# A hybrid layer's depthwise convolution by 16 channels and 8 phases, its layer norm's sums on GpSimd, on 8 cores

## What was changed

There are now 64 groups of 16 channels by 8 phases with 5 shifts each, taken two at a time as 32 pairs. A pair has 10 matmuls of 128 columns and 10 of 16. The sample tails move to a tile of their own, `Ut`, and the taps to an input of their own, loaded to bf16. GpSimd adds each pair into two fp32 tiles (`sums`), and TensorE applies the matrix of ones once, in fp32 (SG). Two gate groups are taken out of the stretch and put behind the last pair, with SG between them. The DMAs that fill U and bring the result back are 8 for each 128 channels where there were 4, with rows half as long.

```diff
-NG, PH, NQ = 32, 4, 9
-MP, MS = TP // PH, LS // PH
-V_ONES, V_MASK, V_B, V_LNG, V_LNB, V_W = 0, 128, 160, 192, 224, 256
-NCONV = 256 + NG * NQ * PH
+NG, PH, NQ = 64, 8, 5
+GC, NPAIR = P // PH, NG // 2
+MP = TP // PH
+MN = MP + NSEQ
+V_ONES, V_MASK, V_B, V_LNG, V_LNB = 0, 128, 144, 208, 272
+NCONV = 336
+NTAPS = NG * NQ * PH
 NCONST = 400 + T + P
 
...
-    stail_d = din("stail", (NG, P, 8 * NSEQ))
+    stail_d = din("stail", (P, NG * 4 * NSEQ))
     cvc_d = din("cvc", (P, NCONV))
+    taps_d = din("taps", (P, NTAPS))
     shg_d = din("shgrn", (2, NSEQ, P, 4 * P))
     wt_d = din("wt", (NT_IN, P, KC * P))
...
-    for g in range(NG):
+    for g in range(NPAIR):
         after(len(dense) + 1, "ST", g)
-        if g + 2 < NG:
+        if g + 2 < NPAIR:
             after(len(dense), "WB", g + 2)
         put("CV", g)
-        if g % 4 != 1:
+        if g % 4 != 1 and g not in (12, 20):
             h, b = g_left.pop(0)
             before(len(dense) + 1, "GE", h, b)
             put("G", h, b)
...
             c = g // 4
             before(len(dense) + 2, "KE", c)
             put("K", c)
+    for i in range(2):
+        h, b = g_left.pop(0)
+        before(len(dense) + 1, "GE", h, b)
+        put("G", h, b)
+        if i == 0:
+            put("SG")
     put("LF")
 
     n0 = len(dense)
-    for g in range(NG):
+    for g in range(NPAIR):
         n = n0 + 1 + int(0.74 * g)
...
-    U = rv.at("U", (P, NG, 160 + TAIL // PH + MP), BF16)
+    U = rv.at("U", (P, NG, NSEQ + TAIL // PH + MP), BF16)
+    Ut = rv.at("Ut", (P, NG, 4 * NSEQ), BF16)
+    uph = [rv.at("uph%d" % i, (P, PH, NSEQ + TAIL // PH + MP), BF16) for i in range(2)]
...
-    sqc = [rv.at("sqc%d" % i, (P, MP + 32), BF16) for i in range(2)]
+    sqc = [rv.at("sqc%d" % i, (P, 2, MN), F32) for i in range(2)]
+    sums = [Region(lo, lo + 1.125).at("sums%d" % i, (P, 2, MN), F32) for i, lo in enumerate((176.5, 52.5))]
...
-                e.wait_ge(u_in[g // 4 % 2], 64 * (g // 8 + 1))
+                e.wait_ge(u_in[g // 4 % 2], 128 * (g // 8 + 1))
                 w = lambda q: Wq[g % 3][:, q, :, :].rearrange("p c r -> p (c r)")
-                group(out[:, 0:MP], [(w(q), U[:, g, 160 + q:160 + q + MP]) for q in range(NQ)])
-                group(out[:, MP:MP + 32], [(w(q), U[:, g, 16 * q:16 * q + 32]) for q in range(NQ)]).then_inc(d_pe, 1)
+                for u in range(2):
+                    gg, c0 = 2 * g + u, MN * u
+                    group(out[:, c0:c0 + MP], [(w(NQ * u + q), U[:, gg, NSEQ + q:NSEQ + q + MP]) for q in range(NQ)])
+                    xs_ = [Ut[:, gg, NSEQ * q:NSEQ * (q + 1)] for q in range(4)] + [U[:, gg, 0:NSEQ]]
+                    ins = group(out[:, c0 + MP:c0 + MN], [(w(NQ * u + q), xs_[q]) for q in range(NQ)])
+                ins.then_inc(d_pe, 1)
             elif kind == "ST":
                 g = s[1]
-                if g == 0:
-                    e.wait_ge(N_dve, 18)
-                    e.wait_ge(m_dve, 34)
-                    e.wait_ge(cvi_dve, 1)
-                e.wait_ge(cv_act, 2 * g + 2)
-                e.matmul(out=st1[:, 0:MP + 32], lhsT=bones, rhs=dcb[:, g, :], start=(g == 0), stop=(g == NG - 1))
-                e.matmul(out=st2[:, 0:MP + 32], lhsT=bones, rhs=sqc[g % 2], start=(g == 0), stop=(g == NG - 1)).then_inc(st_pe, 1)
+                pass
+            elif kind == "SG":
+                ones8 = cvc[:, V_ONES:V_ONES + P]
+                e.wait_ge(N_dve, 18)
+                e.wait_ge(m_dve, 34)
+                e.wait_ge(cvc_in, 16)
+                e.wait_ge(st_pool, 2 * NPAIR)
+                e.matmul(out=st1[:, 0:2 * MN], lhsT=ones8, rhs=sums[0].rearrange("p u m -> p (u m)"), start=True, stop=True)
+                e.matmul(out=st2[:, 0:2 * MN], lhsT=ones8, rhs=sums[1].rearrange("p u m -> p (u m)"), start=True, stop=True).then_inc(st_pe, 1)
...
-                bias = cvc[:, V_B + g:V_B + g + 1]
                 e.wait_ge(d_pe, d_no[s] + 1)
                 if g == 0:
                     e.wait_ge(cvc_in, 16)
                     e.wait_ge(mt_pe, 4)
                 if g >= 2:
-                    e.wait_ge(st_pe, g - 1)
-                e.activation(out=dcb[:, g, :], in_=dps[bank_of[d_no[s]]][:, 0:MP + 32], func=AF.Identity, bias=bias).then_inc(cv_act, 1)
-                e.activation(out=sqc[g % 2], in_=dps[bank_of[d_no[s]]][:, 0:MP + 32], func=AF.Square, bias=bias).then_inc(cv_act, 1)
+                    e.wait_ge(st_pool, 2 * (g - 1))
+                for u in range(2):
+                    gg, ps = 2 * g + u, dps[bank_of[d_no[s]]][:, MN * u:MN * (u + 1)]
+                    bias = cvc[:, V_B + gg:V_B + gg + 1]
+                    e.activation(out=dcb[:, gg, :], in_=ps, func=AF.Identity, bias=bias)
+                    ins = e.activation(out=sqc[g % 2][:, u, :], in_=ps, func=AF.Square, bias=bias)
+                ins.then_inc(cv_act, 1)
             elif kind == "LF":
-                e.wait_ge(lf_dve, 3)
+                e.wait_ge(lf_dve, 5)
                 e.activation(out=rstd, in_=msq, func=AF.Ln, bias=EPS).then_inc(lf_act, 1)
...
                 if n == 0:
-                    e.wait_ge(u_in[0], 256)
-                    e.wait_ge(u_in[1], 256)
+                    e.wait_ge(u_in[0], 512)
+                    e.wait_ge(u_in[1], 512)
...
-                m0 = 32 + 96 * b
+                m0 = NSEQ + 48 * b
...
-                    for mm in range(MS):
-                        src = ufp_s[:, c, :].rearrange("p (q m s) -> p q m s", m=MS, s=PH)[:, :, mm, :]
-                        ins = e.tensor_copy(out=row[:, :, 16 * mm:16 * mm + 16].rearrange("p s q -> p q s"), in_=src)
-                    ins.then_inc(gu_dve, 1)
+                    e.tensor_copy(out=row[:, :, 0:NSEQ].rearrange("p s q -> p q s"), in_=ufp_s[:, c, :].rearrange("p (q s) -> p q s", s=PH)).then_inc(gu_dve, 1)
...
-                wv = cvc[:, V_W + g * NQ * PH:V_W + (g + 1) * NQ * PH].rearrange("p (q r) -> p q r", r=PH)
-                mk = cvc[:, V_MASK:V_MASK + 32]
-                e.tensor_tensor(out=Wq[g % 3], in0=wv.unsqueeze(2).to_broadcast([P, NQ, 32, PH]), in1=mk.unsqueeze(1).unsqueeze(3).to_broadcast([P, NQ, 32, PH]), op=ALU.mult).then_inc(wb_dve, 1)
+                wv = taps[:, 2 * g * NQ * PH:2 * (g + 1) * NQ * PH].rearrange("p (q r) -> p q r", r=PH)
+                e.tensor_tensor(out=Wq[g % 3], in0=wv.unsqueeze(2).to_broadcast([P, 2 * NQ, GC, PH]), in1=mkb.unsqueeze(1).unsqueeze(3).to_broadcast([P, 2 * NQ, GC, PH]), op=ALU.mult).then_inc(wb_dve, 1)
...
-                e.wait_ge(st_pe, NG)
-                e.tensor_scalar(out=mu, in0=st1[:, 0:MP + 32], scalar1=1.0 / 1024, scalar2=None, op0=ALU.mult).then_inc(lf_dve, 1)
+                e.wait_ge(st_pe, 1)
+                e.tensor_scalar(out=mu, in0=st1[:, 0:MN], scalar1=1.0 / 1024, scalar2=None, op0=ALU.mult).then_inc(lf_dve, 1)
                 e.wait_ge(lf_dve, 1)
+                e.scalar_tensor_tensor(out=mu, in0=st1[:, MN:2 * MN], scalar=1.0 / 1024, in1=mu, op0=ALU.mult, op1=ALU.add).then_inc(lf_dve, 1)
+                e.wait_ge(lf_dve, 2)
                 e.tensor_tensor(out=msq, in0=mu, in1=mu, op=ALU.mult).then_inc(lf_dve, 1)
-                e.wait_ge(lf_dve, 2)
-                e.scalar_tensor_tensor(out=msq, in0=st2[:, 0:MP + 32], scalar=1.0 / 1024, in1=msq, op0=ALU.mult, op1=ALU.subtract).then_inc(lf_dve, 1)
+                e.wait_ge(lf_dve, 3)
+                e.scalar_tensor_tensor(out=msq, in0=st2[:, 0:MN], scalar=1.0 / 1024, in1=msq, op0=ALU.mult, op1=ALU.subtract).then_inc(lf_dve, 1)
+                e.wait_ge(lf_dve, 4)
+                e.scalar_tensor_tensor(out=msq, in0=st2[:, MN:2 * MN], scalar=1.0 / 1024, in1=msq, op0=ALU.mult, op1=ALU.add).then_inc(lf_dve, 1)
             elif kind == "LN":
                 g = s[1]
                 if g >= 2:
                     e.wait_ge(ln_act, g - 1)
-                e.tensor_tensor(out=xh[g % 2], in0=dcb[:, g, :], in1=mu, op=ALU.subtract).then_inc(ln_dve, 1)
+                e.tensor_tensor(out=xh[g % 2], in0=dcb[:, 2 * g:2 * g + 2, :], in1=mu.unsqueeze(1).to_broadcast([P, 2, MN]), op=ALU.subtract).then_inc(ln_dve, 1)
                 e.wait_ge(lf_act, 2)
                 e.wait_ge(ln_dve, 2 * g + 1)
-                e.tensor_tensor(out=xh[g % 2], in0=xh[g % 2], in1=rstd, op=ALU.mult).then_inc(ln_dve, 1)
+                e.tensor_tensor(out=xh[g % 2], in0=xh[g % 2], in1=rstd.unsqueeze(1).to_broadcast([P, 2, MN]), op=ALU.mult).then_inc(ln_dve, 1)
             elif kind == "AM":
                 c = s[1]
...
-                    e.dma_start(out=U[:, :, 0:8 * NSEQ], in_=stail_d.rearrange("g p x -> p g x")).then_inc(u_tail, 16)
+                    e.dma_start(out=Ut, in_=stail_d.rearrange("p (g x) -> p g x", g=NG)).then_inc(u_tail, 16)
+            elif kind == "ST":
+                g = s[1]
+                e.wait_ge(cv_act, g + 1)
+                pair = dcb[:, 2 * g:2 * g + 2, :]
+                if g == 0:
+                    for s_ in S0f_out:
+                        e.wait_ge(s_, 128)
```

(68 more changed lines are left out.)

23 lines of the change are left out of this document (12 added, 11 removed).

## The program it belongs to

```python
def causal_dwconv(u, tail, w, b):
    up = jnp.concatenate([tail, u], axis=1)
    y = lax.conv_general_dilated(up, w[:, None, :], window_strides=(1,), padding='VALID',
                                 dimension_numbers=('NWC', 'WIO', 'NWC'), feature_group_count=D_CONV)
    return y + b, up[:, -CONV_TAIL:]
...
    u = c_val * jax.nn.sigmoid(c_glu)
    dc, new_tail = causal_dwconv(u, conv_tail, conv_w, conv_b)
    a = jax.nn.silu(layernorm(dc, ln_conv_g, ln_conv_b)) * jax.nn.silu(c_silu)
    pA = a @ w_conv_out
...
    merged = gt[:, :, 0] * pA + gt[:, :, 1] * pB + gt[:, :, 2] * pC
    return merged @ w_out, new_tail, S_new.astype(S0.dtype)
```

## Where the time went without the edit

| | us |
|---|---|
| three timed runs, median | 1615.99 |
| lowest and highest | 1605.04, 1772.73 |
| the profiled execution, device time | 1612.99 |
| its span on the slowest core (core 7) | 1611.4 |
| spans of all cores | 1592.3 to 1611.4 |
| TensorE matmul busy | 1550.6 (96%) |
| VectorE busy | 617.7 (38%) |
| ScalarE busy | 561.9 (35%) |
| GpSimd busy | 204.5 (13%) |

### Profiler output for the unedited kernel

One profiled execution on the slowest core, in us unless ns is written; L12 is line 12 of the kernel. 1 busy time (PEld: TensorE's weight loads), 2 busy tenths in 40 slices (PEclk: granted clock), 3 DMA queues, 4 the chain that ended last, 5 costly groups with the idle time before them and its releaser, 6 DMA issues.

```text
span 1611.4 us, 29767 instructions; the slowest of 8 cores (1592.3 to 1611.4 us)
## 1 busy us (share of the span) xinstructions
PE 1550.6 (96%) x10436; PEld 912.4 (57%) x10436; DVE 617.7 (38%) x1072; ACT 561.9 (35%) x1163; POOL 204.5 (13%) x319
## 2 busy tenths in 40 slices
PE   3899999999999989999999999999999999999997
PEld 2555555566555657765555566666666666665443
DVE  2665433664442445545244432222222222222253
ACT  3555655674545345544133311111111111111222
POOL 0001000451441101111110000001010100101000
PEclk9999999999999999999999999999999999999999
DMA  8933531567787967879788343434343343536772
GB/s 213 269 90 55 90 66 32 136 132 146 154 166 164 191 113 133 144 133 178 145 149 141 52 112 61 78 60 75 63 71 68 63 76 60 98 66 130 158 247 93
DMA packets 69244, 188.18 MB, mean 117 GB/s; under 512 B 12368, under 2 KB 22864, under 8 KB 64336
## 3 DMA queue, kind: packets, MB, share of 16 engines
q0 software_dynamic: 39824, 118.51, 44.8%
q1 hardware_dynamic: 29280, 67.79, 13.2%
HBM read 278.86 MB, written 22.54 MB: 187 GB/s over the span
## 4 chain that ended last, share of the span: by engine, by line
PE 83%; DMA 10%; ACT 2%; DVE 2%; issue 2%; SPq 1%; POOL 0%; DVEq 0%; ACTq 0%; POOLq 0%
PE dps L660 79%; DMA hgrn_s<-S0f 4%; DMA wu<-wt 1%; DMA xr<-x 1%; DMA U<-uph 1%; DMA xt<-xprev 1%; DMA xt<-x 1%; ACT xs L964 1%; PE asc L660 0%; PE aav L660 0%; SPq L1664 0%; DMA S0f<-shgrn 0%; PE sav L660 0%; DVE xs L1243 0%; PE ssc L820 0%
## 5 line engine op out<-in xcount | busy, mean ns | idle before, releaser
L660 PE MATMUL dps<-hT,wu 128*128 128x384 bf16 (+2 forms) x5376 | 925.5, 327 | 1.4 <-DVE qT L1300 0.9
L660 PEld LDWEIGHTS dps<-hT,wu 128*128 128x128 bf16 x5376 | 515.7, 98 | 350.2 <-issue 9.8
L1161 ACT ACTIVATE gt<-dps,cols 128x384 f32<-128x384 f32 x144 | 83.7, 581 | 464.4 <-PE dps L660 464.4
L1578 POOL DMA_DIRECT2D wu<-wt x136 | 74.0, 545 | 960.0 <-PE dps L660 833.9
L1505 DVE SCALAR_TENSOR_TENSOR tt<-gt,dps 128x384 f32<-128x384 f32 x96 | 53.3, 555 | 262.6 <-PE dps L660 262.6
L660 PE MATMUL dps<-wu,merged 128*128 128x512 bf16 x576 | 126.3, 383 | 2.0 <-DVE xr L1514 2.0
L660 PEld LDWEIGHTS dps<-wu,merged 128*128 128x128 bf16 x576 | 56.7, 99 | 71.4 <-issue 4.7
L1503 DVE SCALAR_TENSOR_TENSOR acc<-gt,dps 128x384 f32<-128x384 f32 x48 | 26.6, 555 | 145.7 <-PE dps L660 145.7
L660 PE MATMUL dps<-wu,hT 128*128 128x512 bf16 x288 | 68.4, 393 | 4.3 <-DVE hT L1261 2.1
L660 PE MATMUL dps<-ob,wu 128*128 128x384 bf16 x384 | 70.3, 326 | 0.0
L660 PE MATMUL dps<-aconv,wu 128*128 128x384 bf16 x384 | 70.3, 326 | 0.0
(11 more groups left out here) (197 smaller groups left out, 1562.3 us busy)
## 6 DMA issues: line engine op xcount, KB each, us to landing
wu<-wt POOLq DMA_DIRECT2D x136, 512.0 KB, 6.5
wu<-w_proj POOLq DMA_DIRECT2D x48, 256.0 KB, 5.6
xt<-x SPq DMA_DIRECT2D x9, 1024.0 KB, 8.2
xr<-x SPq DMA_DIRECT2D x9, 1024.0 KB, 8.9
xt<-xprev SPq DMA_DIRECT2D x8, 1024.0 KB, 7.1
S0f<-shgrn SPq DMA_DIRECT2D x32, 256.0 KB, 3.2
hgrn_s<-S0f SPq DMA_DIRECT2D x32, 256.0 KB, 3.5
wu<-w_kv POOLq DMA_DIRECT2D x16, 512.0 KB, 8.5
```

The costliest lines, as they stand in the source:

```text
L660: ins = e.matmul(out=out, lhsT=l, rhs=r, start=(i == 0), stop=(i == n - 1))
L1161: e.activation(out=gt[n % 2], in_=dps[bank_of[d_no[s]]][:, 0:384], func=AF.Tanh, scale=0.5, bias=cols[:, C_BGATE + i * 16 + f:C_BGATE + i ...
L1578: e.dma_start(out=view, in_=src).then_inc(sem, 16)
```

## Expected

TensorE was taken to bound the kernel in the stretch of convolution groups. The terms, 13 + 10 - 1.5 - 2, were put at 19.5 to 22 us off 1616, so 1595 us, with a range of 1579 to 1612 us.

## Measured

Slower: a run takes 0.96% more time than it did.

| | before | after |
|---|---|---|
| timed runs, median us | 1605.01 | 1622.28 |
| profiled execution, span of the slowest core | 1611.4 | 1622.9 |
| spans of all cores | 1592.3 to 1611.4 | 1607.4 to 1622.9 |
| ratio, 95% interval | | 1.0096 [1.0074, 1.0117] |

The changed kernel is 1% slower; 1595 us, 1.3% under the 1616 us it started from, was forecast. The 1605.01 us of before are the median of six runs; the 1615.99 us ahead of the prediction are the median of the first three of them, one of which (1772.73 us) was disturbed.

What follows compares the result with a forecast made beforehand.

Steps and rivals of the forecast that it cites:

- The work removed: TensorE in the convolution: narrower groups save about 13 us over 32 pairs, dropped ones-matrix matmuls 12 us at most, probably nearer 10.
- Its queue runs almost without a gap, so what its instructions take there is what the stretch takes: Convolution groups: TensorE bounds the kernel there, so its instructions' time, 1.21 us per old group, sets the stretch's length.
- VectorE's and ScalarE's finer pieces stay under TensorE's time too. That is off the path: Convolution: the smaller VectorE and ScalarE pieces take less than TensorE's time, some 3.5 us per pair, and cost nothing.
- The two held-back gate groups hide the last of it: End of the convolution: two gate groups put behind the last pair cover GpSimd's last sums, 1.2 us per pair.
- GpSimd's sums: Convolution: GpSimd's additions take about 0.6 us each, 1.2 us a pair, against some 3.5 us of TensorE, off the path.
- What can be given back: First K block's eviction, which waits for all of U: landing may come later, 0 to 6 us lost, 2 us likeliest.
- The named way to end slower, 1628 us: Transfer into U stretched by as much again while GpSimd's sums hold up weight loads in its queue: over 30 us lost.
- Doubled small packets: Transfer into U: rows half as long and twice as many stretch its 17.82 us by as much again, in the slower ending.

## Afterwards

### Why the prediction was wrong

The change made the kernel 1.0% slower (1605.01 to 1622.28 us, ratio 1.0096 [1.0074, 1.0117]); 1595 us with a range of 1579 to 1612 us was forecast. **The main cause:** TensorE had 20.2 us less to do in the convolution, nearly as forecast, but 18.3 us of waiting took its place there (14.4 us of idle time and 3.9 us at the lower clock). With shorter pairs between them, and in two places a gate block fewer, TensorE came back for a PSUM bank or a weight before VectorE and ScalarE were through with the last gate block; moving the key blocks between the pairs, with no other change, gave 13.1 us of the stretch back. And the stretch ahead of the convolution (from the first gated product to the first convolution matmul), which the change was not thought to touch, grew by 14.8 us, mainly because 64 instead of 32 transfers into U, each of half the size, stand in SyncE's queue with the loads that ScalarE and VectorE need: with that one difference the kernel before grew by 10.9 us there.

- **The work removed: nearly right.** 13 us from the narrower groups and 10 to 12 us from the matmuls with the ones matrix, less 1.5 us for two fp32 sums, were forecast, 21.5 us or more. TensorE's busy time at full clock in the convolution went from 131.4 to 108.6 us; 2.6 us of that are one gate block that moved behind the sums, so 20.2 us are gone. A pair took 0.83 us (0.81 forecast), the two fp32 sums 1.2 us (1 to 2). With the sums back on TensorE 7.5 us of work came back, where 8.5 us follow from the forecast.
- **"Its queue runs almost without a gap, so what its instructions take there is what the stretch takes": true before, not after.** TensorE was idle for 2.2 us of the stretch before and for 16.6 us after.
- **"VectorE's and ScalarE's finer pieces stay under TensorE's time too. That is off the path": the step that failed first.** It compared the sum of an engine's work with TensorE's time, and that sum is fine: 82.6 us of VectorE in 130 us. What counts is one latency. A gate block's eviction takes three ScalarE passes and one of VectorE, 2.6 to 2.9 us from the block's last matmul, and three PSUM banks go round. Eight times two pairs stood between one gate block and the next: 2.4 us and the sums' matmuls before, 1.7 us now, so that the next gate block found its bank full, as it did in places where a key block and one pair, 2.6 us, stood between; and VectorE, which works in order, built the next weights only behind that eviction. On one core TensorE waited 4.5 us for such banks and 8.7 us for such weights. Moving the eight key blocks into those places, with no work added or removed, took the stretch from 129.1 to 116.0 us (16.6 to 6.9 us idle, slow clock 3.9 to 0) and the kernel from 1.0096 to 1.0053 of before.
- **"The two held-back gate groups hide the last of it": their price was not counted.** Taking them out of the stretch left three pairs in a row at two of the eight places. The two longest waits stand there, 2.93 and 3.27 us on all eight cores, and the 3.9 us at the lower clock came behind these two alone: 10.1 of the 18.3 us. No run put these two gate blocks back alone, so how much of it would have been there with two pairs in a row is open.
- **GpSimd's sums: wrong in size, right in effect.** 1.2 us per pair were forecast from an operation of 512 elements at 1047 ns. It was 2.3 us: undisturbed the two took 0.74 and 0.80 us, on average 1.22 and 1.07 us in the convolution, since they and VectorE's weight builds stretched each other (744 to 2043 ns, 1484 to 3179 ns). The Trainium skill, SBUF — State Buffer, section "SBUF: two separate sides", describes the port pair of VectorE and GpSimd as an exclusive lock, taken by a VectorE instruction with two SBUF inputs against a GpSimd one that reads SBUF. The trace agrees with that: the longest of each exceed the shortest by 1.3 and 1.7 us, about the length of one instruction of the other or two. It cost no time that shows: with the sums left out the stretch took 129.4 us, with 16.6 us idle, against 129.1 and 16.6 us with them.
- **"What can be given back": looked for in one place only.** The first key block's eviction was expected to wait 0 to 6 us longer for U. It waited less: 0.6 to 3.4 us on the eight cores, where seven of them had waited 3.7 to 9.7 us. The price of the transfers lay in the 160 us ahead of that: the kernel before, with nothing but its fills cut in two, grew by 10.9 us there and took 1.0073 of its time. Their issues are 0.6 us each on SyncE's queue. In one place eight of them and two small stores held the queue for 7.3 us, the state load behind them landed 11 us after its own issue, and TensorE stood for 11.16 us.
- **Issues or packets: half settled.** Issuing half of the fills from GpSimd's queue, with the same packets, took the stretch from 175.6 to 168.7 us. So about 7 of the 14.8 us hang on how many fills stand in SyncE's queue. The Trainium skill, DMA: Bandwidth & Descriptors, section "Issuing engines are not separate DMA queues", says that another issuing engine saves only the sequencer's time to initiate a transfer, and that this is usually small beside the transfer. For one fill it is small here too, 0.6 us against a median of 3.5 to 5.0 us to landing; 64 of them in one queue are 38 us, with other loads behind them. The other half stays open between the number of packets, the taps, now a load of their own of 640 KB, and the 1 MB of sample tails, now in long rows. The time to landing grew as well as the queue: the constants, a quarter of their former bytes, took 15.2 to 18.4 us from issue to landing (10.6 to 14.0 us before), with half of the fills in the other queue even 19.4 to 25.7 us, but 10.5 to 12.1 us in the kernel before with its fills cut in two, so this delay is not the fills'. Loading the taps in two brought the stretch to 160.9 us but on the cores with the longest spans it only shifted waits, and the kernel didn't gain.
- **The named way to end slower, 1628 us, came near the number by luck.** "Doubled small packets" did make the kernel slower; they did so through loads behind them in a queue, not through the fills' own landing, and GpSimd's part in it did not show. The account closes: 20.2 us gained, 18.3 and 14.8 us given back, and the rest of the kernel 1.3 us shorter once the moved gate block is left out, 11.6 us lost in all; the median core's span grew by 11.5 us (1600.2 to 1611.7 us).
- With both repairs (key blocks moved, half of the fills on GpSimd) the kernel ran in 0.9975 [0.9957, 0.9992] of before. There the convolution is 17.8 us shorter than before (2.6 us of it the moved gate block) and the stretch ahead of it 6.5 us longer; the median core's span is 1594.5 us against 1600.2.

### What to carry to other kernels

Before work is taken from the engine that bounds a stretch, count how many of its steps lie between filling a bank and needing it again, and set the eviction's latency from first to last pass against that, not the other engines' busy shares. A long step that is taken out of such a row shortens the room once more. And when a transfer is split, look at everything that stands behind it in the same queue: the wait shows up under another tensor's name, at an engine that works in order. When taking one wait away only raises another by as much, look for the thing they share.

### What the runs showed of the hardware

- TensorE's clock fell behind long waits: after 11.16 us idle, 16 matmuls of 384 columns took 5.01 us instead of 2.76 us, at a granted clock of 0.54. In the stretch ahead the time lost to the lower clock rose from 2.4 to 10.5 us, so that a wait cost more than its length; in the convolution it was 3.9 us with 16.6 us of idle time, all of it behind the waits of 2.93 and 3.27 us and none behind the shorter ones, and 0 with 6.9 us.
- Issuing a transfer is not always short. On SyncE's queue a fill took 0.6 us at the median, but eight of them took 9.15 us at 549 us; a store that took 0.45 us at the median took 5.08 us at 537 us, and a load of memory tokens 3.18 us at 543 us where the same at 520 us took 0.34 us. The DMA engines were busy throughout from 530 to 558 us.
- Matmuls of 16 columns with a weight of their own ran at about the pace of 8-column ones: a pair of ten wide and ten narrow took 0.83 us.
